# One rounding-remainder subtraction of VectorE moved ahead of a sum in the up-projection of a two-layer decoder trunk

### Which function is being tuned?

```python
D_MODEL = 1024; SEQ = 1024; DEPTH = 2; DEC_BATCH = 8; DEC_SEQ = 8; D_FF = 2816; CONV_WIDTH = 3

    up = jnp.einsum('btd,df->btf', x, w_up)
    hp = jnp.concatenate([conv_prefix, up], axis=1)
    hc = conv_b + sum(conv_w[i] * hp[:, i:i + T] for i in range(CONV_WIDTH))
    new_conv = hp[:, -(CONV_WIDTH - 1):]
    g, u = hc[..., :D_FF], hc[..., D_FF:]
    y = jnp.einsum('btf,fd->btd', jax.nn.gelu(g, approximate=False) * u, w_down)
    x = layer_norm(DEEPNORM_ALPHA * x + y, ln2_g, ln2_b)
```

### What was edited?

The call that computes the low part of block `B_S2` for the next step stands ahead of the sum `v` on VectorE instead of behind the product of the step before. The one for `B_S1` stays where it was. In the last step of a layer neither is called, so nothing changes there. The same instructions run, and no semaphore or buffer changes.

```diff
                     if f:
                         conv_up(l, f - 1)
                     joined(l, f, "u2")
+                    if not last:
+                        block_lo(l, f + 1, B_S2)
                     joined(l, f, "v")
                     if f:
                         product(l, f - 1)
                     if not last:
-                        block_lo(l, f + 1, B_S2)
                         block_lo(l, f + 1, B_S1)
                     else:
                         act_lo(l, 0)
                     if f:
                         rows_evac(l, f - 1)
                     joined(l, f, "u3")
                     joined(l, f, "c22")
```

### Where does the old version spend its time?

The page is one execution under the profiler, slowest core; times in us unless marked ns, Lnnn a source line. Parts: engine busy times, 40 slices in busy tenths (PEclk is TensorE's granted clock), DMA queues, the critical chain, the costliest instruction groups (busy, mean ns, idle before and its releaser), DMA issues.

```text
span 2362.0 us, 35859 instructions
## 1 busy us (share of the span) xinstructions
PE 2224.5 (94%) x14276; PEld 2017.6 (85%) x14276; DVE 1672.4 (71%) x2014; ACT 981.1 (42%) x1773; POOL 826.9 (35%) x444
## 2 busy tenths in 40 slices
PE   7999899799999999999999998987999999999996
PEld 7997677699999998887799876767999999987875
DVE  1467747788777886777636587487877787867677
ACT  3226735534443344343422375444444344443332
POOL 1115234455444550220311342444544555402202
PEclk9999989899999999999999999898999999999998
DMA  5312146122222324765551212451222232355762
GB/s 152 92 33 67 57 127 186 55 83 66 75 84 79 87 61 166 263 210 181 189 133 46 57 39 96 139 169 46 66 75 84 74 91 60 113 221 190 241 217 91
DMA packets 207975, 269.50 MB, mean 114 GB/s; under 512 B 31953, under 2 KB 166585, under 8 KB 207737
## 3 DMA queue, kind: packets, MB, share of 16 engines
q1 hardware_dynamic: 207808, 267.21, 36.8%
HBM read 217.39 MB, written 46.13 MB: 112 GB/s over the span
## 4 chain that ended last, share of the span: by engine, by line
PE 69%; DVE 18%; ACT 5%; issue 3%; DMA 2%; POOL 2%; SPq 1%; DVEq 0%; ACTq 0%; POOLq 0%
PE ps L2055 34%; PE ps L1769 13%; PE ps L1734 9%; PE ps L1994 3%; DVE rl L1424 2%; DVE bnst L1252 1%; DMA wrow<-in_w_down 1%; PE ps L1794 1%; PE ps L1873 1%; DVE bt L1336 1%; DVE nmr L1267 1%; PE ps L1899 1%; PE ps L1888 1%; POOL bl L733 1%; DVE cb L1497 1%
## 5 line engine op out<-in xcount | busy, mean ns | idle before, releaser
L2055 PE MATMUL ps<-bt,bh 128*128 128x272 f32 x3520 | 592.2, 291 | 19.6 <-issue 14.9
L2055 PEld LDWEIGHTS ps<-bt,bh 128*128 128x128 f32 x3520 | 502.2, 190 | 20.7 <-issue 20.7
L938 ACT ACTIVATE bh<-wblk 128x512 fp32r<-128x512 f32 x308 | 183.6, 624 | 511.6 <-POOL wblk L745 275.7
L2055 PE MATMUL ps<-bt,bl 128*128 128x272 f32 x1760 | 366.4, 290 | 0.0
L2055 PEld LDWEIGHTS ps<-bt,bl 128*128 128x128 f32 x1760 | 277.3, 190 | 0.0
L733 POOL TENSOR_TENSOR bl<-wblk,bh 128x512 fp32r<-128x512 f32 x98 | 166.0, 1697 | 310.0 <-ACT bh L938 310.0
L1356 DVE TENSOR_TENSOR bl<-wblk,bh 128x512 fp32r<-128x512 f32 x210 | 164.9, 817 | 137.7 <-ACT bh L938 137.7
L1769 PE MATMUL ps<-rh,ah 128*128 128x512 f32 x792 | 246.2, 392 | 14.2 <-DVE rzd L1238 6.5
L1769 PE MATMUL ps<-rl,ah 128*128 128x512 f32 x792 | 244.1, 389 | 0.0
L2055 PE MATMUL ps<-ba,bh 128*128 128x272 f32 x1408 | 235.9, 290 | 5.5 <-POOL bl L733 4.1
L1424 DVE TENSOR_TENSOR rl<-wrow,rh 128x1024 fp32r<-128x1024 f32 x132 | 191.5, 1452 | 50.2 <-ACT rh L994 50.2
(11 more groups left out here) (223 smaller groups left out, 4130.8 us busy)
## 6 DMA issues: line engine op xcount, KB each, us to landing
wrow<-in_w_down SPq DMA_DIRECT2D x132, 512.0 KB, 4.6
wblk<-in_w_up SPq DMA_DIRECT2D x88, 512.0 KB, 5.2
a_scr<-hg SPq DMA_DIRECT2D x44, 552.0 KB, 2.9
araw<-a_scr SPq DMA_DIRECT2D x88, 192.0 KB, 4.4
wrow<-in_w_out SPq DMA_DIRECT2D x48, 256.0 KB, 5.5
wrow<-in_w_out SPq DMA_DIRECT2D x24, 512.0 KB, 4.0
wraw<-in_w_in SPq DMA_DIRECT2D x10, 1024.0 KB, 6.2
z_scr<-rzc SPq DMA_DIRECT2D x16, 512.0 KB, 3.8
```

The source lines that it names most:

```text
L938: act.activation(bh[b][:], block_of(f, b), ACT.Copy).then_inc(S["u_hi"], 1)
L2055: e = nc.tensor.matmul(out[:, n, :], lhs, rhs[:, HW_ // 2 * n:HW_ // 2 * n + HW_ // 2], start=(k == 0 and m == 0), stop=(k == HK - 1 and m ...
```

### How long did it take before?

| what | value |
|---|---|
| time, median of 3 runs | 2363.69 us (2362.7 to 2370.95) |
| the profiled execution: its own time, its span | 2363.69 us, 2362.0 us |
| TensorE matmul (PE) busy | 2224.5 us, 94% |
| TensorE weight load (PEld) busy | 2017.6 us, 85% |
| VectorE (DVE) busy | 1672.4 us, 71% |
| ScalarE (ACT) busy | 981.1 us, 42% |
| GpSimd (POOL) busy | 826.9 us, 35% |
| share of the chain that ended last: PE, DVE, ACT | 69%, 18%, 5% |
| mean granted clock of TensorE, share of full speed | 0.977 |

### What was expected?

The prediction took the up-projection's ScalarE, GpSimd and VectorE ring, almost at nearly saturated TensorE's pace, as the bound. 0.65 + 1.30 - 1.16 = 0.8 us a step, taken as 0.65, 27 us in all, gave 2390 us, range 2373 to 2402.

### Did it help?

The kernel now needs 1.4% more time.

The changed kernel takes 2399.32 us (median of 4 runs, 2395.91 to 2401.16) against 2364.69 us for the kernel before: slower by 34.6 us, ratio 1.014, 95% interval 1.0117 to 1.0164, which is 28 to 39 us. The profiled execution of the changed kernel has a span of 2396.3 us, that of the kernel before 2362.0 us. The mean granted clock is 0.977 of full speed in both.

A forecast was written before the change was run, and what follows sets the result against it.

The forecast's parts named there:

- the ring: Up-projection: ScalarE, GpSimd and VectorE work runs at almost TensorE's pace; its length per step is what the change sets.
- TensorE's slack of 0.4 us: Up-projection: c22 ends 0.41 us before the next B_11 starts; this was to take some of the 0.8 us growth.
- the sum on GpSimd gives back 1.16 us: Up-projection: GpSimd's sum for B_S2, 2.45 us beside VectorE's product, is undisturbed after the change and 1.16 us shorter.
- v and the product come onto the ring for 1.95 us, net 0.8 a step: Up-projection: v (0.65) and product (1.30) stand behind the B_S2 sum; less 1.16, each step grows 0.8 us.
- the discount from 0.8 to 0.65: Up-projection steps: slack, other overlap and steps where the product already waited for GpSimd cut 0.8 us to 0.65.
- all 42 steps are alike: The change acts in 21 steps of each layer, 42 in all, each counted at 0.65 us, 27 us together.
- v might end just as TensorE wants it: Up-projection: v would end near 715.9, TensorE wants B_S4 at 715.98; a possible stall inside the same 0.8 us.
- The way to the other side: Up-projection: with more slack, GpSimd's sums shorten the ring by 1.16 us, c22 waits vanish, 2360 us; chance of faster 0.03.

### Why was the prediction right, and which term it lacked?

**The main cause.** Most of the slowdown of 34.6 us (95% interval 28 to 39) is a longer ring: work of ScalarE, GpSimd and VectorE in the up-projection, in which each step's work waits for the last step's. From the second step of a layer to the down-projection, 21 steps, TensorE took 448.04 us before and 460.27 after in layer 1, and 447.67 and 460.12 in layer 2: 24.7 us in all. With the move made only in steps 1 to 20 of each layer, and not in the first, the kernel took 2391.55 us against 2364.68, 26.9 more.

The second part is the first step of each layer: 44.57 us before and 48.01 after in layer 1, 44.87 and 48.26 in layer 2, 6.8 us in all. With the move in that step only the kernel took 2369.68 us, 5.0 more, as the later steps gave some of it back. The two parts make 31.5 of the 34.3 us between the two profiled spans. The other 2.8 lie outside the up-projections, where nothing was changed and where traces of these kernels differ by as much: between the two up-projections they have 672.6 us before, 674.8 after, 675.7 with the product alone moved and 669.1 with the move in the first step only.

**That the ring and not TensorE's work sets what the change costs: right.** The prediction read it from 0.41 us between the end of c22 and TensorE's next start, and from a few waits for c22. It is shown by a run of the old order with one extra subtraction of 0.6 us on VectorE behind the rounded block: 2391.52 us against 2368.4, 0.61 us a step, with v on time and TensorE waiting for c22 alone. TensorE's own pace is 21.27 us a step, measured where it waited for nothing (the changed kernel with the product cut to 32 of 1104 columns); the ring's was 21.18 where no weight load was late, and longer where one was. So the ring had 0.1 us a step to spare at best. The prediction named TensorE's slack of 0.4 us among what would make a step's growth smaller. Read at one place of one step, such slack is there once in a layer and not in every step.

**That the sum on GpSimd gives back 1.16 us: right.** The sum for `B_S2` fell from 2.45 to 1.28 us once VectorE no longer ran the product beside it. The Trainium skill, page "SBUF — State Buffer", section "SBUF: two separate sides", calls the port pair of VectorE and GpSimd an exclusive lock that an instruction of VectorE with two SBUF inputs can hold. The traces agree: the product, with both inputs in SBUF, delays the sum by 1.17 us (2.45 less 1.28), while u2 and v, which have one input in PSUM, leave a sum alone: with v in its old place and the product moved, the sum of GpSimd before this one ended at 711.23, 1.16 us behind the end of VectorE's convolution step (710.07), though u2 and v ran from 709.99 to 711.45.

**That v and the product come onto the ring for 1.95 us, net 0.8 a step: right in kind, a little high in size.** The step grew by 21.85 - 21.18 = 0.67 us where no load was late. Back to back v takes 0.63 and the product 1.22 us, and 0.63 + 1.22 - 1.17 = 0.68. Over the 40 moved steps behind the first ones it was 24.7 / 40 = 0.62 us, less than in single steps, as TensorE, late from the first step, still set the pace of 21.27 us in the next two or three. The prediction took 0.65 a step in 42 steps, 27 us. That this meets the 26.9 of the kernel with the move in steps 1 to 20 only is in part luck: the discount from 0.8 to 0.65 was not worked out from rows, and 26.9 is 40 steps at 0.67.

The two terms are of very different worth. With the product alone behind the low part the kernel took 2371.31 us against 2368.4, 0.07 us a step, since what it adds GpSimd's sum gives back. With v alone behind it the kernel took 2387.66 us, 0.35 us a step and the same loss in the first step. v had cost nothing while it stood in the wait. Behind the block it costs its full 0.6 us where the product is there too (21.85 against 21.25 us a step), and 0.28 less where the product is not, as the product then starts sooner and lets GpSimd go sooner.

**That all 42 steps are alike: wrong, and this term was missing.** In the first step of a layer VectorE waits 7.96 us for the rounded block, so v, now behind it, ends at 462.77 us and TensorE, idle for 2.27 us, starts `B_S4`, the last block product of the step, at 462.87. Behind that idle stretch the granted clock was 0.51 for 2.70 us, and `B_S4` took 4.63 us in place of 3.00. Together, less the waits for c22 that the step had before, the first steps cost 6.8 us in the two layers. The prediction had read one step in the middle and multiplied. Mainly for that reason its expected 2390 us fell 9 us short of 2399.32, though inside its range of 2373 to 2402. In the later steps v's lateness by itself costs nothing: with the product cut to 32 of 1104 columns, and v still behind the low part, a step took 21.27 us and TensorE waited for no sum of VectorE in the later steps; that kernel took 2371.5 us, 3 to 4 us more than the kernel before.

**That v might end just as TensorE wants it, inside the same growth: right for the later steps.** In the step read, v ended at 726.14 us and `B_S4` started at 726.20. In the changed kernel TensorE waits for v (5.2 us in 11 waits in layer 1) and for c22 (6.2 us in 17). Both are signs of one ring that is late: together they are how its growth shows on TensorE, and neither comes on top of it.

**The way to the other side, slack in the ring and shorter sums as a gain: did not happen.** GpSimd was busy 44.1 us less over the kernel, but its shorter sum gave back 1.17 us a step where the product, now behind the sum on the ring, added 1.22. The ring had 0.1 us of room a step, too little for a shorter sum alone to matter.

### What carries over to other kernels?

An engine that works its list in order has free time only where it waits, and only the work placed just ahead of the wait uses it: moving a wait for another engine ahead of work that was ready puts that work on the path. Before moving one, follow the ring round once with the trace (each start on each engine against what released it): if its length per step is within one or two tenths of a microsecond of the busiest engine's, what is added beyond that is paid in every step. A gap seen at one place of one step is slack once, not slack per step. Look at the first step by itself: here its waits were longer than those of the later steps, and TensorE lost clock behind them.

### What did the runs show of the hardware?

A stretch in which TensorE is idle can cost more than its length. Behind 2.27 us without a matmul the granted clock was 0.51 for 2.70 us, the lower of its two levels (1.2 and 2.4 GHz), and 24 matmuls of 128 x 272 took 4.63 us in place of 3.00. In the second layer the idle stretch was 2.46 us, and the same 24 matmuls took 4.61. The waits for the two sums of VectorE in the later steps of layer 1 were 1.0 us at most, and the clock was 1.00 from 474 to 927 us.

VectorE's product, which has two inputs in SBUF, and GpSimd's sums lengthen each other, and which of them is longer depends on which comes first: the product took 1.30 us beside a sum of 2.45, and 1.77 beside one of 2.17 when it started 0.74 us ahead of that sum and not with it. That shift alone brought the end of GpSimd's sum forward by 0.28 us, so moving one instruction out from ahead of such a pair changes their cost as well.
